# Differential attention: the two softmax halves mixed with one multiply-add and a ratio, the first half's weight applied at the copy of a head's output

## The chip, the cores and the metric

The kernel runs on one core of one Trainium2 chip. The metric is the device time of one execution in microseconds; the time before is the median of three runs. A profiled execution gives the rows that are shown here; its own time stands in the table below.

## The reference, cut to what matters

One inference step of a decoder layer, for 1024 prompt rows and 64 sample rows. Per row: a norm, one input projection, differential attention (4 heads) beside RWKV-7 time mixing (8 heads), an output projection, and then retrieval of single-neuron experts (PEER), which is where most of the memory traffic lies: for every row, 8 heads choose 16 of 16384 experts each, and each expert is two vectors of 1024 values.

The attention of a head has two score maps. Each goes through its own softmax, and the second, times a scalar `lam`, is subtracted from the first before the values are summed:

```python
s = jnp.einsum('bqhcd,bkhcd->bhcqk', q, k) * (DA_HD ** -0.5)
p = jax.nn.softmax(jnp.where(mask, s, NEG_INF), axis=-1)
a = p[:, :, 0] - lam * p[:, :, 1]
return jnp.einsum('bhqk,bkhe->bqhe', a, v)
```

After attention each head's output of 128 values is normalised (`rms_norm`) and enters the output projection. All arithmetic is float32.

## The kernel before

Rows are worked in nine tiles: eight prompt tiles of 128 rows (tiles 0 to 7) and one of 64 sample rows (tile 8). Each engine has one program, written out in order by hand; the engines meet at semaphores. Every stage (input projection `ip`, time mixing `tm`, attention `at`, output projection `op`, top-k choice `topk`) is a generator that each engine steps through, and a planner merges the stages by fixed costs (`COST`, `merged`, `pulls`), the same way on all engines. Nothing is chosen at run time: an engine that waits holds up all that stands behind it in its own order.

First comes a filling phase: the input projection of all tiles, with time mixing, attention and output projection of tiles 0 and 1, and the top-k choice of tile 0, beside it. Then comes the gather loop of 1088 slots: 128 for each prompt tile and 64 for the sample tile. In a slot:

- POOL (L1040) gathers 128 expert rows of 8 KB, 1 MB in all, into one of nine buffers (eleven at first). It waits until the weighted sum that last used the buffer is done (`v_used`).
- VectorE (L2312) multiplies the first half of the buffer with the repeated hidden rows (`hnR`) and sums.
- ScalarE applies gelu (L1738) and writes the gates into `Z` (L1744).
- PE (L1466) multiplies `Z` with the second half of the buffer into PSUM (`psO`); its last matmul raises `v_used`.

While the slots of tile t run, the steps of tile t+2's time mixing, attention and output projection are dealt out between them, and the top-k choice of tile t+1. So the attention of tiles 2 to 7 and of tile 8 lies inside the gather loop, that of tiles 0 and 1 ahead of it.

The attention of a prompt tile t (`attend`, 45 steps) has four heads of eight steps each. A head works on n = 128(t+1) keys:

- step 0, PE (L1290): the two score maps, into PSUM `B`. PE first waits until the head before was copied out (`o_copied`), since the output shares a bank.
- step 1, VectorE: for each map the causal mask (L2081), the row maximum (L2082), its negative (L2083).
- step 2, ScalarE (L1612): exponentials of both maps into `prob[:, 0]` and `prob[:, 1]`, with their row sums in `sums[:, 0:2]`.
- step 3, VectorE: reciprocals of both sums (L2087), the second times -lam (L2088; `lam[:, 3:4]` holds -lam), the second map times that (L2089), and the first map times its reciprocal plus the second map (L2090), which raises `A_ready`.
- step 4, PE (L1297): t+1 transposes of the mixed map. Step 5, ScalarE (L1617): the copy to SBUF, over `prob[:, 1]`.
- step 6, PE (L1304): t+1 matmuls with the values. Step 7, ScalarE (L1621): the copy of the head's output from PSUM to `mix`, which raises `o_copied`.

After the fourth head the squares, sums and norm of the output follow (L1630, L2100 to L2108). `few` is a small SBUF tensor that holds `sums`, `inv` and `lam`. On VectorE each `chain(...)` waits for the instruction it wraps. The sample tile has code of its own (`attend_sample`); L2120, one instruction on 128x1, stands there.

Other lines named below: L1508 copies projected columns from PSUM with a scale taken from a column `ip_r[:, 2, t]`; L1676 copies transposed rows from PSUM with no scale.

Of the kernel before, what the change touches and what calls it, by code (L numbers as in the profile page):

```python
# [21 lines left out]
ALU = mybir.AluOpType  # L22
ACT = mybir.ActivationFunctionType
# [16 lines left out]
VD = 128  # L40
# [258 lines left out]
def peer(nc, T):  # L299
# [108 lines left out]
    with ExitStack() as ctx:  # L408
# [4 lines left out]
        eps, sums, top2, mx, inv, lam = (few[:, a:b] for a, b in ((0, 2), (2, 4), (4, 6), (6, 8), (8, 12), (12, 16)))  # L413
# [74 lines left out]
        mix = m.sb("mix", [P, D])  # L488
# [76 lines left out]
        with ExitStack() as early:  # L565
            e = Mem(nc, early, "at")
            qT = e.sb("qT", [P, H, P])
            prob = e.sb("prob", [P, 2, SEQ])
# [42 lines left out]
        B = m.ps("B", [P, 4, 512])  # L611

        def sems(tag, names):
            return {n: m.sem(f"{tag}_{n}") for n in names.split()}
# [22 lines left out]
        at = sems("at", """k_in q_in v_in lam_dots lam_exp turned copied scored  # L637
            max_ready exp_done A_ready A_turned AT_ready pv_done o_copied o_squared o_sums o_root o_ready
            page_in pidx_ready sconst_in kp_turned kp_copied ATs_done ATs_copied pickw_ready oT_copied""")
# [850 lines left out]
        def _(act):  # L1490
# [108 lines left out]
            def attend(t):  # L1599
                if t == LAST:  # L1600
                    yield from attend_sample()
                    return
                for t in (t,):
                    n = (t + 1) * P
                    for k in range(AT_STEPS):
                        h, kh = (k - 7) // 8, (k - 7) % 8
                        u = t * H + h
                        if 7 <= k < 39:
                            if kh == 2:
                                for cc in range(2):  # L1610
                                    act.wait_ge(at["max_ready"], 2 * u + cc + 1)
                                    nc.scalar.activation(prob[:, cc, 0:n], B[:, 2 * cc:2 * cc + 2, :].rearrange(  # L1612
                                        "p b k -> p (b k)")[:, 0:n], ACT.Exp, bias=mx[:, cc:cc + 1],
                                        accum_out=sums[:, cc:cc + 1]).then_inc(at["exp_done"], 1)
                            if kh == 5:
                                act.wait_ge(at["A_turned"], u + 1)
                                nc.scalar.activation(AT[:, 0:n], B[:, 0:2, :].rearrange("p b k -> p (b k)")[:, 0:n],  # L1617
                                                     ACT.Copy).then_inc(at["AT_ready"], 1)
                            if kh == 7:
                                act.wait_ge(at["pv_done"], u + 1)  # L1620
                                nc.scalar.activation(mix[:, h * VD:(h + 1) * VD], B[:, 0, 0:VD], ACT.Copy).then_inc(at["o_copied"], 1)  # L1621
                        if k == 40:
                            square(t, P)
                        if k == 42:
                            root(t, P)
                        yield

            def square(t, R):
                act.wait_ge(at["o_copied"], H * min(t + 1, PT) + (1 if t == LAST else 0))
                nc.scalar.activation(at_sq[t == LAST][0:R], mix[0:R, 0:H * VD], ACT.Square).then_inc(at["o_squared"], 1)  # L1630

            def root(t, R):
                act.wait_ge(at["o_sums"], t + 1)
                nc.scalar.activation(hst[0:R, 1, :], hst[0:R, 0, :], ACT.Sqrt, bias=eps[0:R, 0:1],
                                     scale=1.0 / VD).then_inc(at["o_root"], 1)
# [129 lines left out]

            junk = psW[:, 256:512]
            run(slot, {"ip": project, "tm": mix_in_time, "at": attend, "op": project_out, "topk": topk})
            for n in range(TOTAL - ACT_LAG, TOTAL):
                gate(n)
# [4 lines left out]
        def _(dve):  # L1774
            dve.wait_ge(set_up, 7)
            dve.wait_ge(first_in, 16 * FIRST_IN)
            chain = Chain(dve, dve_chain)
# [282 lines left out]
            def attend(t):  # L2060
                if t == LAST:
                    yield from attend_sample()
                    return
                for t in (t,):
                    n = (t + 1) * P
                    for k in range(AT_STEPS):
                        if k == 5:
                            dve.wait_ge(at["turned"], 2 * t + 1)
                            nc.vector.tensor_copy(kv[:, t, 0, :], B[:, 0, :]).then_inc(at["copied"], 1)
                        if k == 6:  # L2070
                            dve.wait_ge(at["turned"], 2 * t + 2)
                            nc.vector.tensor_scalar(qT[:].rearrange("p h t -> p (h t)"), B[:, 1, :], HD ** -0.5, None,
                                                    ALU.mult).then_inc(at["copied"], 1)
                        h, kh = (k - 7) // 8, (k - 7) % 8
                        u = t * H + h
                        if 7 <= k < 39:
                            if kh == 1:
                                for cc in range(2):
                                    dve.wait_ge(at["scored"], 2 * u + cc + 1)
                                    sc_ = B[:, 2 * cc:2 * cc + 2, :].rearrange("p b k -> p (b k)")  # L2080
                                    chain(nc.vector.tensor_tensor(sc_[:, n - P:n], sc_[:, n - P:n], causal[:], ALU.add))  # L2081
                                    chain(nc.vector.reduce_max(top2[:, cc:cc + 1], sc_[:, 0:n], axis=AX_X))  # L2082
                                    nc.vector.tensor_scalar(mx[:, cc:cc + 1], top2[:, cc:cc + 1], -1.0, None,  # L2083
                                                            ALU.mult).then_inc(at["max_ready"], 1)
                            if kh == 3:
                                dve.wait_ge(at["exp_done"], 2 * u + 2)
                                chain(nc.vector.reciprocal(inv[:, 0:2], sums[:]))  # L2087
                                chain(nc.vector.tensor_tensor(inv[:, 3:4], inv[:, 1:2], lam[:, 3:4], ALU.mult))  # L2088
                                chain(nc.vector.tensor_scalar(prob[:, 1, 0:n], prob[:, 1, 0:n], inv[:, 3:4], None, ALU.mult))  # L2089
                                nc.vector.scalar_tensor_tensor(prob[:, 0, 0:n], prob[:, 0, 0:n], inv[:, 0:1], prob[:, 1, 0:n],  # L2090
                                                               ALU.mult, ALU.add).then_inc(at["A_ready"], 1)
                        if k == 41:
                            norm_sum(t, P)
                        if k == 43:
                            norm(t, P)
                        yield

            def norm_sum(t, R):
                dve.wait_ge(at["o_squared"], t + 1)
                nc.vector.reduce_sum(hst[0:R, 0, :], at_sq[t == LAST][0:R].rearrange("p (h d) -> p h d", h=H), axis=AX_X).then_inc(at["o_sums"], 1)  # L2100

            def norm(t, R):
                at_o = mix[0:R, 0:H * VD].rearrange("p (h d) -> p h d", h=H)
                dve.wait_ge(at["o_root"], t + 1)
                chain(nc.vector.reciprocal(hst[0:R, 2, :], hst[0:R, 1, :]))
                chain(nc.vector.tensor_tensor(at_o, at_o, hst[0:R, 2, :].unsqueeze(2).broadcast_to([R, H, VD]),
                                                 ALU.mult))
                nc.vector.scalar_tensor_tensor(at_o, at_o, 1.0 - LAM0,  # L2108
                                               subln[0:R].unsqueeze(1).broadcast_to([R, H, VD]), ALU.mult,
                                               ALU.mult).then_inc(at["o_ready"], 1)  # L2110
# [191 lines left out]
            def slot(n):  # L2302
# [13 lines left out]
                if t and n == begin(t) + 14:  # L2316
                    norm_y(t - 1)

            run(slot, {"ip": project, "tm": mix_in_time, "at": attend, "op": project_out, "topk": topk})
            take_out(LAST)  # L2320
            norm_y(LAST)
# [110 lines left out]
```

## Time and profile before

| | |
|---|---|
| median of 3 runs | 3935.95 us |
| the three runs | 3935.95, 3946.15, 3930.47 us |
| profiled execution, its own time | 3929.9 us |
| its span | 3928.1 us |
| mean granted TensorE clock | 0.794 of full speed |
| PE busy | 2876.3 us (73%) |
| VectorE (DVE) busy | 2599.3 us (66%) |
| ScalarE (ACT) busy | 1289.5 us (33%) |
| GpSimd (POOL) busy | 1367.6 us (35%) |
| moved by DMA | 1431.66 MB, 364 GB/s over the span |

How to read it: the span is the time from the first to the last record of the execution. Busy times are sums over the span, and engines work beside each other. Engines: PE is TensorE, DVE VectorE, ACT ScalarE, POOL GpSimd. L2089 is line 2089 of the kernel. A wait is given with what ended it, as worked out from semaphore events. DMA share is the mean busy share of the core's 16 DMA engines; it can come out slightly above 1 in a short stretch. The chain of waits is followed back from the last instruction, at each step to what released it.

### The profile page before, as it was taken

The page shows a single profiled execution, that of the slowest core. Times are in us where ns is not written, and L with a number is a line of the kernel's source. Part 1 is how long each engine was busy: PE and PEld are TensorE (multiplying, and loading weights), DVE is VectorE, ACT ScalarE, POOL GpSimd, SP SyncE. Part 2 cuts the span into 40 slices and gives each one's busy share as a digit, 9 for nine tenths or more (in the row PEclk, how much of TensorE's full clock was granted, in tenths as well). Part 3 has the DMA queues.
Part 4 walks back from the last instruction along what each step waited for, and adds up shares of the span by engine and source line. Part 5 has one row for each costly group of instructions (what it writes and reads, how often), then busy time and mean ns, then how long its engine had stood idle before and what let it go on. Part 6 is the DMA issues. An engine that isn't in the chain of part 4 may idle for free.

```text
span 3928.1 us, 54696 instructions
## 1 busy us (share of the span) xinstructions
PE 2876.3 (73%) x20366; PEld 1348.2 (34%) x20366; DVE 2599.3 (66%) x5836; ACT 1289.5 (33%) x3597; POOL 1367.6 (35%) x1190
## 2 busy tenths in 40 slices
PE   6899999775678676766766776677576758866565
PEld 3654454342224232322332243224232315521111
DVE  2422456398568948884987598768866776446954
ACT  1311211334332524342434334433433224432232
POOL 1000000244334434443444343434343456533453
PEclk9999999887787787878777777878777667777565
DMA  8534524799999999999999999999999999999998
GB/s 312 196 142 172 194 73 166 307 420 420 422 419 402 420 422 410 419 409 420 413 418 402 419 412 411 385 419 412 393 410 393 375 343 414 405 408 422 416 408 355
DMA packets 254827, 1431.66 MB, mean 364 GB/s; under 512 B 27521, under 2 KB 45457, under 8 KB 110305
## 3 DMA queue, kind: packets, MB, share of 16 engines
q0 software_dynamic: 163232, 1162.26, 72.6%
q1 hardware_dynamic: 91328, 265.89, 17.9%
q8 instruction: 161, 2.64, 0.3%
q14 instruction: 106, 0.86, 0.1%
HBM read 1373.21 MB, written 54.85 MB: 364 GB/s over the span
## 4 chain that ended last, share of the span: by engine, by line
DMA 25%; DVE 17%; PE 16%; issue 5%; POOL 1%; ACT 1%; another core or an unknown queue 0%; SPq 0%; DVEq 0%; ACTq 0%; POOLq 0%
DMA pe_buf<-in_experts,pe_idx 24%; DVE pe_buf L2312 6%; PE pe_psO L1466 4%; PE pe_psH L1448 2%; PE pe_B L1412 2%; POOL pe_buf L1040 1%; PE pe_B L1365 1%; DVE pe_few L2082 1%; PE pe_B L1111 1%; PE pe_B L1304 1%; DMA op_w<-in_w_out 1%; PE pe_B L1395 1%; DVE pe_topi L2191 0%; PE pe_B L1118 0%; PE pe_psW L1436 0%
## 5 line engine op out<-in xcount | busy, mean ns | idle before, releaser
L1040 POOL DMA_INDIRECT pe_buf<-in_experts,pe_idx x1088 | 1281.2, 1178 | 2442.9 <-PE pe_psO L1466 1637.1
L2312 DVE CUSTOM_DVE_ANT_0 pe_buf<-pe_buf,pe_hnR 128x1024 f32<-128x1024 f32 x1088 | 1316.5, 1223 | 695.0 <-DMA pe_buf<-in_experts,pe_idx 647.4
L1466 PE MATMUL pe_psO<-pe_buf,pe_Z 128*32 128x256 f32 x8704 | 843.8, 485 | 631.6 <-ACT pe_Z L1744 599.4
L1738 ACT ACTIVATE pe_gelu<-pe_dot 128x1 f32<-128x1 f32 x1088 | 219.2, 201 | 1622.7 <-DVE pe_dot L2312 1570.2
L1466 PEld LDWEIGHTS pe_psO<-pe_buf,pe_Z 128*32 128x32 f32 x8704 | 215.2, 123 | 1299.0 <-ACT pe_Z L1744 993.5
L1448 PE MATMUL pe_psH<-pe_hn,pe_pick 128*128 128x512 f32 x544 | 415.8, 856 | 44.9 <-ACT pe_hnR L1720 41.3
L1077 PE MATMUL ip_B<-ip_w,ip_xT 128*128 128x512 f32 (+1 forms) x1008 | 430.4, 577 | 16.2 <-DMA ip_w<-in_w_in 16.2
L1744 ACT ACTIVATE pe_Z<-pe_gl,pe_gelu 128x8 f32<-128x8 f32 x1088 | 327.2, 301 | 43.3 <-PE pe_psO L1466 0.4
L1412 PE MATMUL pe_B<-op_wkr,pe_mix 128*128 128x512 f32 (+1 forms) x576 | 270.0, 613 | 9.5 <-DMA op_wkr<-scratch_wk_rows 9.4
L1077 PEld LDWEIGHTS ip_B<-ip_w,ip_xT 128*128 128x128 f32 x1008 | 190.0, 194 | 211.1 <-issue 205.6
L1448 PEld LDWEIGHTS pe_psH<-pe_hn,pe_pick 128*128 128x128 f32 x544 | 108.9, 247 | 175.6 <-issue 88.8
L1720 ACT ACTIVATE pe_hnR<-pe_psH 128x512 f32<-128x512 f32 x272 | 158.6, 583 | 26.4 <-PE pe_psH L1448 24.6
L1412 PEld LDWEIGHTS pe_B<-op_wkr,pe_mix 128*128 128x128 f32 (+1 forms) x576 | 104.2, 189 | 149.8 <-issue 144.7
L1395 PE MATMUL pe_B<-op_w,op_mT 128*128 128x512 f32 (+1 forms) x288 | 145.8, 633 | 5.7 <-DMA op_w<-in_w_out 5.7
L1835 DVE TENSOR_TENSOR ip_o<-ip_o,ip_mu 128x512 f32<-128x512 f32 (+1 forms) x36 | 22.5, 625 | 160.5 <-ACT ip_o L1508 156.2
L1738 ACT ACT_TABLE_LOAD x79 | 101.4, 1283 | 1.4
L1297 PE MATMUL pe_B<-pe_ident,at_prob 128*128 128x128 f32 x144 | 37.5, 421 | 87.7 <-DVE at_prob L2090 87.7
L2312 DVE DVE_READ_ACCUMULATOR2_ANT pe_dot<- 128x1 f32 x1088 | 89.6, 82 | 0.0
L1508 ACT ACTIVATE ip_o<-ip_B,ip_r 128x512 f32<-128x512 f32 (+1 forms) x45 | 29.0, 644 | 184.5 <-PE ip_B L1077 182.3
L1192 PE MATMUL pe_B<-tm_Tt,tm_X 64*64 64x64 f32 x1312 | 86.7, 234 | 0.6 <-ACT tm_X L1578 0.6
L1262 PE MATMUL pe_B<-tm_Tn,tm_ML 64*64 64x64 f32 x1312 | 57.1, 245 | 37.6 <-DVE tm_Tt L1965 24.7
L1192 PEld LDWEIGHTS pe_B<-tm_Tt,tm_X 64*64 64x64 f32 x1312 | 79.3, 149 | 5.6 <-ACT tm_X L1578 3.5
(344 smaller groups left out, 3600.6 us busy)
## 6 DMA issues: line engine op xcount, KB each, us to landing
op_wkr<-scratch_wk_rows SPq DMA_DIRECT2D x36, 2048.0 KB
ip_w<-in_w_in SPq DMA_DIRECT2D x18, 2048.0 KB, 9.0
op_w<-in_w_out SPq DMA_DIRECT2D x9, 2560.0 KB
pe_buf<-in_experts,pe_idx POOLq DMA_INDIRECT x1088
op_w<-in_w_out SPq DMA_DIRECT2D x9, 1024.0 KB
ip_w<-in_peer_wq SPq DMA_DIRECT2D x4, 2048.0 KB, 11.2
scratch_wk_rows<-wk_wkc SPq DMA_DIRECT2D x16, 512.0 KB, 6.0
tm_ps<-scratch_moved_rows SPq DMA_DIRECT2D x8, 896.0 KB
```

The source lines that it names most:

```text
L1040: pool.indirect_dma_start(buf[b][:], None, T["experts"], bass.IndirectOffsetOnAxis(ap=idx[:, t % 2, h * NJ + j:h * NJ + j + 1], axis=0)).t ...
L1077: last = nc.tensor.matmul(unit_bank(g)[:, 0:cols_of(n)], ip_xT[:, t % MOST, k, :], ip_w[:, load % 2, k, 0:cols_of(n)], start=(k == 0), sto ...
L1192: last = nc.tensor.matmul(B[cp, bank, 256 + col:256 + col + CH], X[cp, h, :], Tt[cp, h, :], start=True, stop=True)
L1262: last = nc.tensor.matmul(B[cp, h // 4, h % 4 * CH:(h % 4 + 1) * CH], ML[cp, lv % 2, h, :], rhs, start=True, stop=True)
L1395: last = nc.tensor.matmul(B[0:R, 2 + half, :], op_mT[:, n, 0:R], w_out[:, n, half * 512:(half + 1) * 512], start=(n == 1), stop=(n == 0))
L1412: last = nc.tensor.matmul(B[0:R, n_, :], mix[:].rearrange("p (k t) -> p k t", k=KD)[:, n, 0:R], wkr[:, n_ % 2, :, n, :], start=(n == 0), s ...
L1448: nc.tensor.matmul(psH[:], pick[:].rearrange("p i k -> p (i k)"), hn[:, half * 512:(half + 1) * 512], start=True, stop=True).then_inc(f["h ...
L1466: last = nc.tensor.matmul(psO[32 * x:32 * x + 32, j // 4, :], Z[:, n % NZ, 24 - 8 * turn:56 - 8 * turn], buf[home[n]][:, D + x * QUART:D + ...
L1720: nc.scalar.activation(hnR[:, g_ % 2, half * 512:(half + 1) * 512], psH[:], ACT.Copy).then_inc(f["hnR_ready"], 1)
L1738: nc.scalar.activation(gelu[:, col:col + 1], dot[:, col:col + 1], ACT.Gelu_apprx_tanh).then_inc(f["gelu_done"], 1)
L1744: nc.scalar.activation(Z[:, n % NZ, 24:32], gl[:, n // PH % 2, h, :], ACT.Copy, scale=gelu[:, col:col + 1]).then_inc(f["Z_ready"], 1)
L2312: nc.vector.tensor_tensor_reduce(buf[b][:, 0:D], buf[b][:, 0:D], hnR[:, n // PH % 2, :], 1.0, 0.0, ALU.mult, ALU.add, dot[:, n % (NBUF + E ...
```

## The change

With p0, p1 the exponentials, s0, s1 their sums, the mixed map is p0/s0 - lam p1/s1. It is written as (1/s0) (p0 + r p1) with r = -lam s0/s1. L2088 now works out r (the reciprocal of s1, times -lam, times s0) in one instruction with two multiplications. L2089 is taken out. L2090 now takes the second map times r plus the first. The factor 1/s0 is applied where the head's output is copied from PSUM (L1621), as the scale of that copy, read from `inv[:, 0:1]`. The sample tile is as it was.

```diff
--- before.py
+++ after.py
@@ -1618,7 +1618,8 @@
                                                      ACT.Copy).then_inc(at["AT_ready"], 1)
                             if kh == 7:
                                 act.wait_ge(at["pv_done"], u + 1)
-                                nc.scalar.activation(mix[:, h * VD:(h + 1) * VD], B[:, 0, 0:VD], ACT.Copy).then_inc(at["o_copied"], 1)
+                                nc.scalar.activation(mix[:, h * VD:(h + 1) * VD], B[:, 0, 0:VD], ACT.Copy,
+                                                     scale=inv[:, 0:1]).then_inc(at["o_copied"], 1)
                         if k == 40:
                             square(t, P)
                         if k == 42:
@@ -2085,9 +2086,9 @@
                             if kh == 3:
                                 dve.wait_ge(at["exp_done"], 2 * u + 2)
                                 chain(nc.vector.reciprocal(inv[:, 0:2], sums[:]))
-                                chain(nc.vector.tensor_tensor(inv[:, 3:4], inv[:, 1:2], lam[:, 3:4], ALU.mult))
-                                chain(nc.vector.tensor_scalar(prob[:, 1, 0:n], prob[:, 1, 0:n], inv[:, 3:4], None, ALU.mult))
-                                nc.vector.scalar_tensor_tensor(prob[:, 0, 0:n], prob[:, 0, 0:n], inv[:, 0:1], prob[:, 1, 0:n],
+                                chain(nc.vector.scalar_tensor_tensor(inv[:, 3:4], inv[:, 1:2], lam[:, 3:4], sums[:, 0:1],
+                                                                     ALU.mult, ALU.mult))
+                                nc.vector.scalar_tensor_tensor(prob[:, 0, 0:n], prob[:, 1, 0:n], inv[:, 3:4], prob[:, 0, 0:n],
                                                                ALU.mult, ALU.add).then_inc(at["A_ready"], 1)
                         if k == 41:
                             norm_sum(t, P)
```

## Rows read from the trace of the kernel before

**Rows 1.** Part 2 of the page: DMA share in tenths and GB/s in 40 slices

```profile
DMA  8534524799999999999999999999999999999998
GB/s 312 196 142 172 194 73 166 307 420 420 422 419 402 420 422 410 419 409 420 413 418 402 419 412 411 385 419 412 393 410 393 375 343 414 405 408 422 416 408 355
```

**Rows 2.** Busy time by stretch, around the attention of tiles 2 to 7

```profile
core 0: us, PE busy (x) PEld busy (x) DVE busy (x) ACT busy (x) POOL busy (x), PEclk, DMA share, GB/s
925.00:980.00 55.00, 29.92 (x188) 12.07 (x188) 48.48 (x124) 28.67 (x76) 19.80 (x17) 0.69 1.02 420
1300.00:1360.00 60.00, 35.84 (x254) 16.08 (x246) 56.55 (x141) 33.68 (x87) 25.40 (x21) 0.74 1.02 420
1685.00:1740.00 55.00, 33.56 (x233) 15.02 (x233) 51.21 (x124) 31.91 (x79) 23.71 (x20) 0.75 0.99 400
2060.00:2110.00 50.00, 31.41 (x228) 15.89 (x232) 45.28 (x105) 27.18 (x68) 21.96 (x18) 0.77 0.97 381
2430.00:2490.00 60.00, 37.49 (x243) 19.03 (x243) 51.33 (x118) 31.58 (x76) 23.71 (x20) 0.75 0.91 358
2790.00:2860.00 70.00, 45.41 (x308) 23.79 (x300) 59.37 (x137) 35.92 (x81) 23.86 (x22) 0.77 0.93 368
```

**Rows 3.** Timeline of PE and POOL in tile 7: start, us, what, idle before

```profile
2830.54 1.97 PE L1297 MATMUL pe_B<-pe_ident,at_prob 128*128 128x128 f32 x8 [9.03 <-DVE at_prob L2090]
...
2832.44 1.93 PE L1466 MATMUL pe_psO<-pe_buf,pe_Z 128*32 128x256 f32 x16
...
2833.82 1.46 POOL L1040 DMA_INDIRECT pe_buf<-in_experts,pe_idx  x1 [10.27 <-PE pe_psO L1466]
```

**Rows 4.** Waits of the whole run: us in total, times, longest

```profile
PE pe_B L1297 <- DVE at_prob L2090: 87.7, 22, 9.0
```

**Rows 5.** Chain of waits around tiles 4, 5, 6 and 7: start, us, what

```profile
1689.40 0.56 DVE at_prob L2089
...
2059.35 0.63 DVE at_prob L2089
...
2432.15 0.70 DVE at_prob L2089
...
2846.17 0.77 DVE at_prob L2089
2846.93 0.02 issue
2846.96 1.30 DVE at_prob L2090
...
2848.30 1.97 PE pe_B L1297 x8
```

**Rows 6.** Busy time in the stretches of tiles 0 and 1 (columns as in rows 2)

```profile
280.00:330.00 50.00, 48.15 (x136) 21.66 (x135) 18.41 (x54) 11.27 (x31) 0.00 (x0) 1.00 0.52 190
605.00:655.00 50.00, 42.05 (x113) 19.14 (x112) 31.38 (x96) 11.14 (x28) 0.00 (x0) 0.93 0.46 169
```

**Rows 7.** Groups of instructions by line and shape: busy us, mean ns of one

```profile
L2089 DVE TENSOR_SCALAR at_prob<-at_prob,pe_few 128x128 f32<-128x128 f32 x4 | 1.1, 286 | 0.1
...
L2089 DVE TENSOR_SCALAR at_prob<-at_prob,pe_few 128x1024 f32<-128x1024 f32 x4 | 3.0, 754 | 0.1
...
L2088 DVE TENSOR_TENSOR pe_few<-pe_few 128x1 f32<-128x1 f32 x32 | 5.1, 160 | 1.1
...
L2120 DVE SCALAR_TENSOR_TENSOR at_coefl<-at_coef,pe_few 128x1 f32<-128x1 f32 x1 | 0.2, 212 | 0.0
...
L1508 ACT ACTIVATE ip_o<-ip_B,ip_r 128x512 f32<-128x512 f32 x36 | 24.7, 686 | 167.4 <-PE ip_B L1077 167.3
...
L1676 ACT ACTIVATE op_mT<-pe_B 128x512 f32<-128x512 f32 x16 | 8.9, 587 | 10.3 <-PE pe_B L1384 10.1
...
L1621 ACT ACTIVATE pe_mix<-pe_B 128x128 f32<-128x128 f32 x32 | 8.8, 275 | 60.5 <-PE pe_B L1304 58.6 <-issue 2.0
```

**Rows 8.** Timeline of tile 7: the slot's matmuls and the copy beside them

```profile
2836.89 0.64 PE L1466 MATMUL pe_psO<-pe_buf,pe_Z 128*32 128x256 f32 x8
2837.00 0.28 ACT L1621 ACTIVATE pe_mix<-pe_B 128x128 f32<-128x128 f32 x1 [2.81 <-PE pe_B L1304]
```

## Prediction

> **What bounds the kernel now.** I read the 40 slices first, then the long waits, then the stretches around each tile's attention, and last the chain of waits inside those stretches.
>
> From the ninth slice to the end the DMA engines stand at nine tenths and mostly move 402 to 422 GB/s [rows 1]. That is the gather loop: 1088 gathers of expert rows, of 1 MB each. While they run at that rate the loop can't go faster, whatever VectorE does. What can still be won is the time in which the gathers run dry, so the question is whether the removed instruction lies there.
>
> The stretches answer it [rows 2]. Around the attention of tiles 2 and 3 the DMA share is 1.02 at 420 GB/s: nothing is lost. Around tile 4 it is 400 GB/s, tile 5 381, tile 6 358, tile 7 368. Against 420 that is 55 x (1 - 400/420) = 2.6 us of lost transfer time for tile 4, and in the same way 4.6, 8.9 and 8.7 us, together 24.8 us. The reader is to see that the loss grows with the tile: a head of tile t works on 128(t+1) keys, while the slots dealt out beside it stay the same.
>
> Why the gathers run dry is seen in tile 7 [rows 3]. PE sits 9.03 us at the transposes of L1297 until VectorE has written the mixed probabilities (L2090). The weighted sum of the slot (L1466) stands behind them in PE's order; only after it is a buffer free, and POOL has by then waited 10.27 us for it. Over the whole run PE idles 87.7 us at L1297 for L2090, 22 times in 32 heads [rows 4]. VectorE is late because it works through slots, top-k and attention in one order: it is busy 59.37 of 70 us around tile 7 [rows 2].
>
> The chain of waits runs through this place. In tile 7 it goes from L2089 over L2090 to the transposes [rows 5], and the same stands in the last three heads of tiles 4, 5, 6 and 7: twelve L2089 pieces, the first at 1689.40, the last at 2846.17. The first head of each of these tiles is not on it; buffers filled ahead cover it.
>
> **The change, part by part.** *The multiply L2089 goes.* On the chain its pieces are 0.56, 0.63, 0.70 and 0.77 us in tiles 4 to 7, and the 0.02 us of issue behind each goes too [rows 5]. Three heads each: 3 x (0.56 + 0.63 + 0.70 + 0.77) + 12 x 0.02 = 8.2 us. Each tile's part (1.7 to 2.4 us) is below the transfer time lost there (2.6 to 8.9), so there is enough dry time to give back. What is late next is still VectorE: L2090 itself and the row maxima stay. Gathers that start earlier meet an engine with idle time there, and behind tile 7 they run at full rate, so the time isn't lost again nearby. For the other heads I take nothing: in tiles 2 and 3 no transfer time is lost [rows 2], and in tiles 0 and 1 PE is filled by the input projection, 48.15 of 50 and 42.05 of 50 us busy [rows 6], which covers 0.3 us of VectorE. Were every cover gone, all 32 heads would count: L2089 goes in eight equal steps from 286 to 754 ns [rows 7], 32 x 0.52 = 16.6 us, with issue 17.2.
>
> *L2088 takes a second operand.* A tensor_tensor on 128x1 takes 160 ns; the one scalar_tensor_tensor of that shape, L2120, takes 212 [rows 7]. It stays on the chain: 12 x 0.05 = 0.6 us. Bounds: nothing (the shape is the same), or all 32 heads at 0.05, 1.7 us. I take L2120, the nearest row.
>
> *L2090 swaps its two tensors.* Shape, operation, memory and engine stay, and both tensors were operands of it before: 0, and 0 at both ends.
>
> *The copy L1621 gets its scale from a column.* The trace has no such copy on 128x128. On 128x512 out of PSUM, a copy with a scale from a column (L1508) takes 686 ns, one without (L1676) 587 [rows 7]: 0.10 us. In a head of tile 7 the copy runs from 2837.00 to 2837.28 beside the slot's matmuls, which last to 2837.53 [rows 8], so 0.10 fits, and I take that for the first three heads of each tile. In a tile's last head nothing follows on PE to cover it: 4 x 0.10 = 0.4 us. Bounds: nothing, or all 32 at 0.10, 3.2 us. No table is loaded for it, since the function stays Copy. Behind the copy on ScalarE stand the next slot's gelu and gate, each 0.10 us later at worst.
>
> *Order and waits.* No wait is added. The copy now reads `inv` two steps after VectorE wrote it; the next head's reciprocal waits for exponentials that ScalarE issues behind that copy. No DMA moves, and SP and POOL issue the same.
>
> **Sum:** -8.2 + 0.6 + 0.4 = -7.2 us. The profiled execution took 3929.9 us (span 3928.1, 1.8 us around it), so it would take 3922.7. It lies 6.05 us below the median of the three runs, 3935.95; the same difference from the median gives **3928.7 us**.
>
> **The rivals.** *Transfers hide it all.* The gathers are the bound at every point and the dry time only moves: what VectorE gives back at L2089 is taken by its next late piece. For it: 402 to 422 GB/s in most slices [rows 1], and VectorE's stretches are so full that its order decides, not one instruction. Against: L2089 is on the chain in twelve heads [rows 5], and 24.8 us are missing [rows 2]. Time: 3936, no change. The Trainium skill (SBUF — State Buffer, "A bandwidth-pool intuition that's wrong") holds that HBM is almost always the end-to-end bottleneck. By that rule the whole sum would be 0; tile 3 agrees with it (420 GB/s), tile 6 does not (358).
>
> *The copy becomes the late piece; slower.* The scaled copy stands on the way from a head's output to the next head's scores (L1290 waits for it through `o_copied`), and ahead of the next slots' gelu. It decides if the gain of L2089 stays hidden and the slot's matmuls no longer cover the copy, as where they end earlier than in [rows 8]. Price: 32 x 0.10 + 32 x 0.05 = 4.9 us, 3940.9 us. Against: the copy ends 0.25 us before those matmuls do.
>
> *More than the chain shows.* Also the first heads and the early tiles count, because VectorE gives back its time to whatever stands behind. For it: VectorE is over 94% busy around tile 3 (56.55 of 60 us) [rows 2]. Time: 3935.95 - 17.2 = 3918.7. Against: tiles 2 and 3 lose no transfer time.
>
> That the multiply would still run is no rival: the line is gone and nothing takes its place.
>
> **How the numbers follow.** Forecast 0.58, hidden 0.20, copy late 0.09, more gain 0.13. The three runs of before span 15.7 us, 0.4%, so about 0.5% (19.7 us) is what a measurement can tell from no change. The most that the removal can be worth, 17.2 us, lies inside that; only the largest gain with a run on the low side passes it, 0.06. Slower by that much needs the copy's 4.9 us four times over: 0.03. So no change, 0.91. Around the forecast I allow 5 us for the runs' spread. The range takes in the hidden case and most of both outer ones: 3916 to 3942.
>
> **What would show it.** Right: no tensor_scalar on the probabilities; VectorE's busy sum down by about 16 us (16.6 less, 1.7 more at L2088); L1621 near 375 ns; L2090 unchanged; PE's idle time at L1297 down by several us; transfer rates around tiles 4 to 7 above 400, 381, 358 and 368, tile 3 unchanged at 420. Wrong: the rates as before (the gain is hidden), or L1290 waiting for L1621 more than now (the copy). A median outside 3916 to 3942, or VectorE's busy time not lower, would make the prediction wrong.

## The result, and the profile after

The changed kernel takes 3921.82 us (median, 3913.30 to 3930.40); beside it the kernel before took 3933.28 (3922.97 to 3946.15). The ratio is 0.9973 with an interval of 0.9964 to 0.9982: 10.6 us less, between 7.1 and 14.2. The profiled execution took 3917.25 us, 4.6 below its own median.

VectorE first. Groups of the changed kernel by line and shape (busy us, mean ns of one | idle before):

```profile
L1621 ACT ACTIVATE pe_mix<-pe_B,pe_few 128x128 f32<-128x128 f32 x32 | 11.7, 366 | 58.4 <-PE pe_B L1304 58.4
...
L2089 DVE SCALAR_TENSOR_TENSOR pe_few<-pe_few 128x1 f32<-128x1 f32 x32 | 7.0, 220 | 1.1
```

The multiply over the probabilities is gone, and the ratio of the weights is a small instruction of 220 ns, against 160 for the old product [rows 7]. The copy grew from 275 to 366 ns. The mix itself (L2090 before, L2091 now) kept its 26.2 us in 32 instructions. VectorE's busy sum went from 2599.3 to 2586.0 us.

Long waits of the whole run (us in total, times, longest):

```profile
PE pe_B L1297 <- DVE at_prob L2091: 77.8, 22, 8.3
```

This answers [rows 4]: as many waits, 9.9 us less in sum (a second profile of the kernel before has 87.6 us). In the timeline of tile 7 (start, us, what, idle before) the same wait and POOL's wait behind it stand as in [rows 3], each shorter by the length of one removed multiply, about 0.7 us (9.03 to 8.30, 10.27 to 9.53):

```profile
2818.23 1.97 PE L1297 MATMUL pe_B<-pe_ident,at_prob 128*128 128x128 f32 x8 [8.30 <-DVE at_prob L2091]
...
2821.51 1.46 POOL L1040 DMA_INDIRECT pe_buf<-in_experts,pe_idx  x1 [9.53 <-PE pe_psO L1466]
```

The chain of waits still runs through this place, now over the small instruction where [rows 5] had the multiply (start, us, what):

```profile
2816.64 0.23 DVE pe_few L2089
2816.87 0.03 issue
2816.89 1.30 DVE at_prob L2091
2818.19 0.04 issue
2818.23 1.97 PE pe_B L1297 x8
```

The stretches around the attention of tiles 2 to 7, moved so that the same heads lie in them as in [rows 2], with the same columns:

```profile
918.00:973.00 55.00, 29.98 (x196) 12.06 (x196) 48.26 (x126) 29.07 (x77) 20.49 (x18) 0.72 1.02 420
1288.00:1348.00 60.00, 34.03 (x214) 15.63 (x214) 52.84 (x133) 30.37 (x77) 21.79 (x19) 0.72 1.02 420
1678.00:1733.00 55.00, 33.96 (x233) 15.91 (x233) 50.56 (x121) 32.08 (x79) 23.98 (x21) 0.76 0.98 394
2053.00:2103.00 50.00, 32.23 (x234) 15.58 (x234) 45.81 (x108) 28.96 (x72) 24.65 (x19) 0.81 1.00 401
2421.00:2481.00 60.00, 37.33 (x267) 18.42 (x267) 53.50 (x126) 34.13 (x79) 25.51 (x22) 0.78 0.91 357
2779.00:2849.00 70.00, 46.34 (x324) 23.90 (x324) 59.29 (x138) 38.20 (x88) 23.93 (x23) 0.78 0.97 384
```

Worked out as in the prediction, the transfer time lost is 3.4, 2.3, 9.0 and 6.0 us in tiles 4 to 7, together 20.7 instead of 24.8. In this pair of profiles tiles 5 and 7 gained 2.3 and 2.7, and tiles 4 and 6 did not; below, other kernels show that the split over the tiles is not fixed.

The rest of the difference of the two profiles can't be put down to the change. Their spans differ by 12.6 us (3928.1 and 3915.5), and 6.1 of these are there before the first gather starts (timeline of POOL in the changed kernel; before, it starts at 745.49):

```profile
739.37 1.03 POOL L1040 DMA_INDIRECT pe_buf<-in_experts,pe_idx  x1 [655.39 <-issue]
```

In the profiles of the experiments below that start lies anywhere from 740.9 to 749.4: at 740.9 where only tiles 4 to 7 were changed, so that nothing of the change came before it, at 747.0 where tiles 0 and 1 were changed, and at 746.4 in the changed kernel once more. So it is spread between executions. From the first gather to the last, the two profiles of the changed kernel take 3143.5 and 3147.8 us, two of the kernel before 3149.9 and 3146.8. A single pair of profiles can't resolve a gain of a few us; medians of many runs must.

### The profile page after: what moved, and what is told of

Read it like the earlier page. It is cut to its first block, busy times and chain, and to the rows that moved or that the text cites. A ratio compares the mean times of both kernels' runs of the same rounds, so it can differ in the third digit from the quotient of the medians.

```text
span 3915.5 us, 54664 instructions
## 1 busy us (share of the span) xinstructions
PE 2852.9 (73%) x20366; PEld 1325.0 (34%) x20366; DVE 2586.0 (66%) x5804; ACT 1294.1 (33%) x3597; POOL 1365.1 (35%) x1190
## 4 chain that ended last, share of the span: by engine, by line
DMA 27%; DVE 17%; PE 15%; issue 3%; POOL 2%; ACT 2%; DVEq 0%; SPq 0%; ACTq 0%; POOLq 0%
DMA pe_buf<-in_experts,pe_idx 26%; DVE pe_buf L2313 6%; PE pe_psO L1466 4%; PE pe_psH L1448 2%; PE pe_B L1412 2%; POOL pe_buf L1040 1%; DMA op_w<-in_w_out 1%; PE pe_B L1365 1%; DVE pe_few L2083 1%; PE pe_B L1111 1%; PE pe_B L1304 1%; DVE pe_topi L2192 0%; PE pe_B L1118 0%; DVE pe_scores L2193 0%; PE pe_B L1297 0%
## 5 line engine op out<-in xcount | busy, mean ns | idle before, releaser
L2313 DVE CUSTOM_DVE_ANT_0 pe_buf<-pe_buf,pe_hnR 128x1024 f32<-128x1024 f32 x1088 | 1317.9, 1223 | 754.0 <-DMA pe_buf<-in_experts,pe_idx 733.9
L1077 PE MATMUL ip_B<-ip_w,ip_xT 128*128 128x512 f32 (+1 forms) x1008 | 427.6, 574 | 16.6 <-DMA ip_w<-in_w_in 16.6
L1297 PE MATMUL pe_B<-pe_ident,at_prob 128*128 128x128 f32 x144 | 37.5, 421 | 77.8 <-DVE at_prob L2091 77.8
L1111 PE MATMUL pe_B<-pe_Sp,tm_qrT 128*64 128x128 f32 x256 | 61.6, 327 | 21.4 <-DVE pe_Sp L2056 20.7
```

Source lines behind the costliest of these rows:

```text
L1077: last = nc.tensor.matmul(unit_bank(g)[:, 0:cols_of(n)], ip_xT[:, t % MOST, k, :], ip_w[:, load % 2, k, 0:cols_of(n)], start=(k == 0), sto ...
L1111: nc.tensor.matmul(B[cp, bank, pr * P:(pr + 1) * P], qrT[:, n, pr, cp], Sp[:, pr].rearrange("p k i -> p (k i)"), start=True, stop=False, s ...
L2313: nc.vector.tensor_tensor_reduce(buf[b][:, 0:D], buf[b][:, 0:D], hnR[:, n // PH % 2, :], 1.0, 0.0, ALU.mult, ALU.add, dot[:, n % (NBUF + E ...
```

## The experiments

The theory is the prediction's own: only the late tiles' multiplies count, as dry time of the gathers, and the copy costs next to nothing. Against it stand "transfers hide it all", "the copy becomes late" and "all heads count". Each ratio is to the kernel before, run beside it. None of these kernels leaves work out; the added multiplies and the added scale use a column of ones.

**The kernel before, unchanged,** to see the size of nothing.

> The kernel before, unchanged, as a second profile of the same program. Every theory expects a ratio of 1.000. What it is for: in the profile of the changed kernel the first gather starts at 739.37 us and in that of before at 745.49 us, 6.1 us apart, ahead of any stretch in which the prediction counted a gain. If the start of the first gather in this profile lies away from 745.49 by some microseconds, those 6.1 us are what two executions of one program differ by; if it lies within 1 us of it, the filling phase did gain.

Measured: 3933.89 us, ratio 1.0004 (0.9993 to 1.0016). So about 4.5 us is what such a comparison can't tell from nothing. Its profile is also a control for the dry time: around tiles 4 to 7 the gathers run at 394, 382, 359 and 364 GB/s (stretches of 55, 50, 60 and 70 us from 1685, 2060, 2430 and 2792 us), so 3.4, 4.5, 8.7 and 9.3 us are lost, together 26.0. Two profiles of one program thus differ by 1.2 us in this sum, and the 20.7 of the changed kernel lies clear of both.

**The new form in some tiles only.** Three kernels choose the old or the new three lines, and the scale of the copy, by the tile:

```diff
+ if t >= 4:      # second kernel: t < 4; third kernel: t < 2
+     chain(nc.vector.scalar_tensor_tensor(inv[:, 3:4], inv[:, 1:2], lam[:, 3:4], sums[:, 0:1], ALU.mult, ALU.mult))
...
+ else:
      chain(nc.vector.tensor_tensor(inv[:, 3:4], inv[:, 1:2], lam[:, 3:4], ALU.mult))
...
- B[:, 0, 0:VD], ACT.Copy)
+ B[:, 0, 0:VD], ACT.Copy, scale=inv[:, 0:1] if t >= 4 else 1.0)
```

Tiles 4 to 7:

> The changed form in the heads of tiles 4 to 7 alone, the form of before in tiles 0 to 3. Theory of the prediction (the gain lies where the gathers run dry): all of the gain of the full change, 7 to 11 us faster than before, ratio 0.9972 to 0.9982. Rival (VectorE's time counts in every head): half of the removed time or a little more, since tiles 4 to 7 hold 10.5 of the 16.6 us: ratio about 0.9983. Rival (the gain comes from the filling phase): 1.000.

Tiles 0 to 3:

> The changed form in the heads of tiles 0 to 3 alone, the form of before in tiles 4 to 7. Theory of the prediction: no change, ratio 0.9995 to 1.0005 (removed: 6.2 us of VectorE's time, all of it covered). Rival (VectorE's time counts in every head): 4 to 6 us faster, ratio 0.9985 to 0.9990. Rival (filling phase): the whole 10 us, ratio 0.9973.

Tiles 0 and 1:

> The changed form in the heads of tiles 0 and 1 alone, which lie ahead of the gather loop. Theory of the prediction: no change, ratio 0.9995 to 1.0005, and the first gather starts within the spread of the kernel before. Rival (filling phase): the first gather starts about 6 us earlier than in the kernel before, ratio 0.9985.

Measured: 3925.14 us, 0.9985 (0.9974 to 0.9995) for the late tiles, so -5.9 us; 3930.38, 0.9997 (0.9987 to 1.0006) for the early four; 3931.82, 0.9996 (0.9985 to 1.0007) for the first two. Only the late tiles show a gain. It is a little smaller than the 0.9972 to 0.9982 expected, and as near to the 0.9983 of the rival "every head counts"; its interval, -10.2 to -2.0 us, holds both, so this run alone doesn't choose between them. That the early tiles are worth nothing at all isn't shown: the intervals reach down to -5.1 us for tiles 0 to 3 and to -5.9 for tiles 0 and 1.

The stretches around tiles 4 to 7 in the kernel with the new form there alone:

```profile
1685.00:1740.00 55.00, 36.63 (x251) 17.18 (x252) 49.46 (x121) 29.12 (x78) 25.70 (x22) 0.78 0.99 401
2060.00:2110.00 50.00, 31.23 (x245) 14.41 (x244) 44.73 (x109) 27.05 (x67) 27.32 (x22) 0.83 1.00 403
2430.00:2490.00 60.00, 37.89 (x267) 18.87 (x267) 52.67 (x126) 31.63 (x78) 25.83 (x21) 0.80 0.99 394
2790.00:2860.00 70.00, 45.75 (x324) 24.32 (x324) 61.48 (x142) 39.10 (x89) 25.50 (x24) 0.81 0.94 373
```

They lose 2.5, 2.0, 3.7 and 7.8 us, together 16.0: here tile 6 has the largest fall, 5.2 us. But just ahead of it, between the attention of tiles 5 and 6, this kernel lost 7.5 us more than the kernel before (last section), so a part of that may have moved and not been won. In the kernel with the new form in tiles 0 to 3 alone, whose late tiles are those of before, tile 4 runs at 416 GB/s and tile 5 at 367, so 0.5 and 6.3 us are lost where [rows 2] give 2.6 and 4.6: loss moves from one tile to the next, while the sum stays (24.6, with 362 and 363 GB/s in tiles 6 and 7). So the sum over the four tiles says more than a single tile, and is itself good to some us.

**The scaled copy alone,** on the kernel before:

```diff
- B[:, 0, 0:VD], ACT.Copy)
+ B[:, 0, 0:VD], ACT.Copy, scale=ones[:, 0:1])
```

> The kernel before with one edit: the copy of a head's output takes a scale from a column of ones, nothing is removed. It prices the added term alone. Theory of the prediction: 0.09 to 0.10 us more for each copy, hidden beside the slot's matmuls in most heads, together 0.4 us, ratio 0.9995 to 1.0006. Rival (the copy becomes the late piece): 3 us, ratio 1.0008 or more, and the scores' matmuls wait longer for the copy.

Measured: 3931.46 us against 3931.86, ratio 0.9997 (0.9986 to 1.0009), with the copy at 366 ns. The 32 x 0.09 us cost nothing that can be measured, but the interval's upper end, 3.5 us, doesn't exclude the 3 us of the rival. What speaks against it is in the profile: L1290 waits 4.1 us in sum for the copy, against 3.9 and 4.2 in the two profiles of before, and the stretches of tiles 4 to 7 lose 24.5 us (396, 388, 357 and 369 GB/s in the stretches of [rows 2]), no more than before.

**More multiplies,** to see the same wait from the other side. First one more in all 32 heads, then two more in tiles 4 to 7, then two more in tiles 0 to 3:

```diff
  chain(nc.vector.tensor_scalar(prob[:, 1, 0:n], prob[:, 1, 0:n], inv[:, 3:4], None, ALU.mult))
+ for _ in range(2 if t >= 4 else 0):   # or once in all heads; or 2 if t < 4
+     chain(nc.vector.tensor_scalar(prob[:, 1, 0:n], prob[:, 1, 0:n], ones[:, 0:1], None, ALU.mult))
```

One more in all heads:

> The kernel before with a second multiply of the same shape (by a column of ones) in all 32 heads: the removed cost doubled. Theory of the prediction (only the heads of tiles 4 to 7 count, there one for one): 8 to 11 us slower, ratio 1.0021 to 1.0028. Rival (every head counts): 17 us, ratio 1.0043. Rival (the transfers hide it all): 1.000.

Measured: 3935.71 us, ratio 1.0012 (1.0003 to 1.0021): 4.7 us more, which is less than the 8 to 11 expected; the interval goes from 1.2 to 8.3. Its profile agrees with the smaller size: tiles 4 to 7 run at 396, 364, 356 and 353 GB/s (55 us from 1685, 55 from 2060, 60 from 2432 and 70 from 2795) and lose 30.8 us, 6.0 more than in [rows 2].

Two more in tiles 4 to 7:

> The kernel before with two more multiplies in the heads of tiles 4 to 7 alone: 2 x 10.5 = 21 us of VectorE's time. Theory of the prediction: the chain of each tile holds three of its four heads and now, with less in hand, the fourth too, so 16 to 21 us slower, ratio 1.0042 to 1.0054. Rival (transfers hide it, or the gain came from elsewhere): under 5 us, ratio below 1.0013.

Measured: 3948.22 us, 1.0042 (1.0028 to 1.0055): 16.5 us more (11.0 to 21.6), at the low end of what the theory said. The stretches of this kernel show where they are (tiles 3 to 7, columns as above):

```profile
1305.00:1365.00 60.00, 35.58 (x246) 16.09 (x246) 56.56 (x141) 34.10 (x89) 25.67 (x22) 0.74 1.02 420
1690.00:1748.00 58.00, 33.48 (x233) 15.35 (x233) 53.77 (x127) 31.79 (x78) 23.11 (x20) 0.74 0.94 373
2065.00:2123.00 58.00, 33.03 (x224) 17.05 (x224) 50.94 (x118) 29.02 (x72) 21.55 (x19) 0.73 0.90 356
2440.00:2504.00 64.00, 37.18 (x255) 18.51 (x259) 56.47 (x128) 31.10 (x75) 22.48 (x19) 0.75 0.85 339
2805.00:2877.00 72.00, 43.48 (x300) 22.95 (x300) 63.36 (x142) 34.51 (x78) 23.93 (x21) 0.76 0.87 345
```

Tile 3, where nothing was added, stays at 420 GB/s. Tiles 4 to 7 now lose 6.5, 8.8, 12.3 and 12.9 us (the first is 58 x (1 - 373/420)), together 40.5 instead of 24.8: 15.7 more, against 16.5 more on the clock of the run. The transposes' wait grew with it, from 87.7 us [rows 4]:

```profile
PE pe_B L1297 <- DVE at_prob L2092: 107.3, 26, 10.6
```

This is the clearest evidence for the mechanism: of 21 us of VectorE's work added in the late heads 16.5 turn into time, by way of dry gathers.

Another explanation would be that the multiply held up the gathers' issue on POOL while it ran. In the trace of the kernel before, one of the 32 multiplies overlaps a gather instruction of POOL, by 0.44 us; that is too little for the gain.

Two more in tiles 0 to 3:

> The kernel before with two more multiplies in the heads of tiles 0 to 3 alone: 2 x 6.2 = 12.4 us of VectorE's time. Theory of the prediction: covered by the projection in tiles 0 and 1 and by filled buffers in tiles 2 and 3, so 0 to 3 us slower, ratio 1.0000 to 1.0008. Rival (every head counts): 12 us, ratio 1.0032.

Measured: 3934.86 us, ratio 1.0013 (1.0003 to 1.0022): 5 us more (1.2 to 8.7) for 12.4 us of added work. The theory had 0 to 3; the median lies beyond that, the interval holds a part of it. Stretches of this kernel, tiles 3 and 5:

```profile
1303.00:1369.00 66.00, 37.31 (x256) 16.42 (x256) 61.65 (x157) 36.04 (x90) 27.95 (x23) 0.74 1.01 412
...
2061.00:2113.00 52.00, 30.77 (x224) 15.33 (x224) 46.95 (x110) 29.08 (x70) 21.24 (x18) 0.79 0.93 365
```

Tile 3 falls from 420 to 412 GB/s, 1.3 us lost: its cover holds for what is there but is thin. Tile 5, with nothing added, has 365 instead of 381 (6.8 us lost, 4.6 before). This needs no late effect of the added work: tile 4 loses only 0.7 here (415 GB/s), so tiles 4 and 5 together lose 7.5 us against 7.2, and the same shift stood above in the kernel whose early tiles had less work. Where the rest of the 5 us lies isn't shown.

**The changed kernel once more,** beside further versions:

> The changed kernel once more, on this chip beside the runs of before and beside the next two kernels. Ratio 0.9964 to 0.9982 expected by every theory; its profile shows how far the start of the first gather and the dry time of each stretch vary between executions of one program.

Measured: 3925.29 us, ratio 0.998 (0.997 to 0.999), so -7.9 us. The long wait is 77.4 us (22 times, longest 8.3), as in the first profile. Its stretches of tiles 4 to 7:

```profile
1685.00:1740.00 55.00, 34.07 (x233) 16.05 (x233) 50.41 (x121) 32.06 (x79) 23.83 (x21) 0.76 0.98 396
2060.00:2110.00 50.00, 32.19 (x234) 15.60 (x234) 45.78 (x108) 28.96 (x72) 24.61 (x19) 0.81 1.00 408
2428.00:2488.00 60.00, 38.18 (x267) 18.59 (x267) 53.12 (x125) 33.78 (x78) 24.79 (x22) 0.76 0.91 351
2793.00:2863.00 70.00, 45.78 (x324) 24.34 (x324) 61.49 (x141) 39.04 (x91) 25.82 (x24) 0.81 0.95 379
```

They lose 3.1, 1.4, 9.9 and 6.8 us, together 21.2. So the sum repeats, 21.2 after 20.7, and here the split over the tiles does too.

**Another instruction off the same path.** The negation behind each row maximum (L2083 of before, 64 times) falls away if the scores are computed negated and the row minimum is taken:

```diff
- B[:, 1, :], HD ** -0.5, None,
+ B[:, 1, :], -HD ** -0.5, None,
...
- chain(nc.vector.reduce_max(top2[:, cc:cc + 1], sc_[:, 0:n], axis=AX_X))
- nc.vector.tensor_scalar(mx[:, cc:cc + 1], top2[:, cc:cc + 1], -1.0, None, ALU.mult).then_inc(at["max_ready"], 1)
+ nc.vector.tensor_reduce(mx[:, cc:cc + 1], sc_[:, 0:n], AX_X, ALU.min).then_inc(at["max_ready"], 1)
...
- ACT.Exp, bias=mx[:, cc:cc + 1],
+ ACT.Exp, bias=mx[:, cc:cc + 1], scale=-1.0,
...
- a["causal"] = np.where(at[None, :] <= at[:, None], 0.0, NEG).astype(np.float32)
+ a["causal"] = np.where(at[None, :] <= at[:, None], 0.0, -NEG).astype(np.float32)
```

> The changed kernel with one more VectorE instruction gone for each score map: the scores are scaled by the negative factor, the mask is added with the opposite sign, the row reduction takes a minimum and so gives the negated maximum directly, and the negation on 128x1 goes (0.15 us and 0.03 us behind it, two for each head; in tiles 4 to 7 5.8 us in all, in tiles 0 to 3 as much again). Theory of the prediction (VectorE's time counts in the heads of tiles 4 to 7, early tiles hardly): 3 to 6 us below the changed kernel, ratio to before 0.9955 to 0.9972. Rival (VectorE's time no longer counts, since L2089 was the last that did): as the changed kernel, 0.9973.

Measured: 3917.65 us, ratio 0.9965 (0.9956 to 0.9975), on top of the change; 7.6 us below the changed kernel beside it (3925.29), more than the 3 to 6 expected, though the two intervals still touch (0.9975 here, 0.9970 there). The long wait is shorter again:

```profile
PE pe_B L1297 <- DVE at_prob L2089: 73.8, 21, 7.9
```

**More slots beside the late heads,** by the planner's costs, on the changed kernel; then both together:

```diff
+ COST_AT = {4: 1.5, 5: 1.6, 6: 1.8, 7: 1.9}
...
- costs += [COST_LAST_AT if item == ("at", LAST) else COST[item[0]]] * steps_of(item)
+ costs += [COST_LAST_AT if item == ("at", LAST) else COST_AT.get(item[1], COST["at"]) if item[0] == "at"
+           else COST[item[0]]] * steps_of(item)
```

> The changed kernel with the attention steps of tiles 4, 5, 6, 7 planned at costs 1.5, 1.6, 1.8, 1.9 in place of 1.3, so that they are dealt out over more slots; no instruction is added or removed. Theory of the prediction (the gathers run dry because too few slots stand beside a late tile's heads): the transfer rate in those stretches rises, some of the 20 us or so that are still lost there comes back, 5 to 12 us below the changed kernel, ratio to before 0.9943 to 0.9960. Rival (the loss only moves to the time mixing and projection, which get fewer slots): the same or slower than the changed kernel, 0.9970 or more.

> The changed kernel with both edits, the row minimum without the negation and the attention steps of tiles 4 to 7 over more slots. The two took 0.8 per mille each from the changed kernel's 0.9973 alone (0.9965 and 0.9965). If they draw on different dry time, the ratio to before is about 0.9957; if they draw on the same (once the steps have more slots, VectorE's time hides again), it stays at 0.9965.

Measured: 3921.32 us, 0.9965 (0.9953 to 0.9978) with the slots alone, 3917.29 us, 0.9962 (0.9949 to 0.9976) with both. The slots' median is 4.0 us below that of the changed kernel beside it, which their interval can't separate from it; 5 to 12 were expected. Both together, in five runs, can't choose between the two values expected for them, and aren't shown to be ahead of the row minimum alone.

The trace of the kernel with more slots says why so little came of it. First the stretch of tile 6's attention, then the one ahead of tile 5's, from the end of tile 4's (time mixing and projections):

```profile
2400.00:2476.00 76.00, 49.61 (x352) 24.25 (x352) 67.80 (x164) 41.44 (x100) 31.60 (x28) 0.75 1.02 420
1741.00:2036.00 295.00, 215.18 (x1786) 95.70 (x1786) 206.51 (x444) 98.65 (x294) 113.71 (x97) 0.80 1.00 406
```

and the latter in the kernel before:

```profile
1741.00:2034.00 293.00, 214.47 (x1814) 96.93 (x1806) 210.86 (x454) 100.01 (x301) 118.04 (x100) 0.79 1.01 417
```

Around all four late tiles the gathers now run at 420 or 421 GB/s: the dry time there is gone. But in the four stretches ahead of them they fall to 410, 406, 413 and 405 GB/s, where the kernel before has 417, 417, 415 and 417: 31.9 us are lost there in place of 9.7. So the loss moved to the time mixing and projections, as the rival had it. PE's wait for the mixed map did not shorten (80.3 us in sum, 77.8 in the changed kernel): it costs time only where the filled buffers don't cover it.

## Why the prediction came out as it did

*What bounds it: dry gathers around late heads.* Shown for work that comes or goes there. The late tiles alone gave -5.9 us, two more multiplies there +16.5, with 15.7 us of new dry time in just those stretches. The lost transfer time follows VectorE's work in the late heads: 24.8 and 26.0 us in the two profiles of before, 20.7, 21.2 and 16.0 with the multiply gone, 30.8 with one more in all heads, 40.5 with two more. That dry time won there stays won isn't general: with more slots it came back ahead of each tile.

*Twelve L2089 pieces, 8.2 us.* This is the term that carries the result, and the count under it was misread. The chain of before holds fourteen L2089 pieces, not twelve: in tiles 5 and 6 the first head's is on it too. Of the fourteen, eleven lead over L2090 to the transposes; behind 2042.70, 2093.33 and 2414.98 the chain goes on with VectorE's own next work.

```profile
2042.70 0.63 DVE at_prob L2089
...
2414.98 0.70 DVE at_prob L2089
```

By the same working that is 3 x 0.56 + 4 x 0.63 + 4 x 0.70 + 3 x 0.77 + 14 x 0.02 = 9.6 us, and the sum -8.5 in place of -7.2. Measured were -10.6 (-7.1 to -14.2) and -7.9 (-4 to -12). Both intervals hold either sum, so the size isn't shown wrong. In the profiles the dry time fell by 3.6 to 5.3 us in the changed kernel and by 8.8 to 10.0 with the new form in the late tiles alone, a part of which may have moved; that is on both sides of the term. What the prediction had wrong besides is the even share: it gave each of tiles 4 to 7 its own 1.7 to 2.4 us, and both profiles of the changed kernel show tiles 5 and 7 with all of it. As loss moves between neighbouring tiles where the late code is the same, it stays open whether tiles 4 and 6 gain nothing in every execution.

*Behind tile 7 the gathers run at full rate.* A misreading of [rows 1]: the slices from 2946 to 3240 us have 393, 375 and 343 GB/s, among the lowest of the loop. Over these 294 us the rate is 370, so 35 us are lost there, more than around tiles 4 to 7 together. The changed kernel has 370 there too (2940 to 3234 us), so this cost the forecast nothing, but the largest dry stretch was overlooked.

*The time, 3928.7, and the range.* Measured were 3921.82. Of the 6.9 us between, 2.7 are the median of before, which went from 3935.95 over three runs to 3933.28 over fourteen. The range, 3916 to 3942, held the hidden case as well, so that the time lies in it says little for the mechanism; the experiments do. "No change, 0.91" rested on 0.5% as what a measurement can tell; with fourteen runs of each kernel the interval is 0.09% to either side, and the gain stands clear of nothing.

*The other heads at nothing.* The new form in tiles 0 to 3 gave -1.2 us (-5.1 to +2.4), an interval that holds nothing and also a gain of some us. As a rule it was too strict: with 12.4 us more work there the run took 5 us longer (1.2 to 8.7), and tile 3 began to lose transfer time. 420 GB/s told that nothing was lost, not how much cover was left.

*L2088 as a scalar_tensor_tensor, 0.05 us more.* Measured 220 against 160 ns, 0.06.

*L2090 swapped, 0.* Measured 26.2 us in both profiles.

*The copy, 0.10 us more and 0.4 us in the sum.* 366 ns against the forecast 375. The 0.4 us of the last heads is too small to show: the scaled copy alone changed the time by a ratio of 0.9997 (0.9986 to 1.0009). The wait of L1290 for the copy, one of the signs named for being wrong, did grow, from 3.9 to 4.7 us in sum, against 9.9 us less at L1297. The Trainium skill (ScalarE: Activation LUTs, "What ACT_TABLE_LOAD costs") has an added cost of about 93 ns for each operand that is a column of 128 values; the trace agrees, with 366 - 275 = 91.

*VectorE's busy sum, about 16 us less.* It fell by 13.3. The two terms given for it, 16.6 less and 1.7 more, already make 14.9, so "about 16" was loose; the small instruction took 0.2 us more in 32 heads than that, and L2312, which the change doesn't touch, 1.4 more (1316.5 to 1317.9).

*Rates in the late tiles above 400, 381, 358 and 368.* Right for tiles 5 and 7, wrong for 4 and 6 (394 and 357). Tile 3 stayed at 420 as said.

*The rivals.* "Transfers hide it all" is out: a ratio of 0.9973, and 1.0042 for more work in the same place. The Trainium skill (SBUF — State Buffer, "A bandwidth-pool intuition that's wrong") states that HBM, and not SBUF, is almost always the end-to-end bottleneck; taken as a bound on the whole kernel, this would make the removal worth nothing. The trace agrees in tile 3 (420 GB/s) and not in the late tiles (357 GB/s around tile 6). "The copy becomes late; slower" is out by the result itself, which is faster; that the copy took a part of the gain, up to 3.5 us, is not excluded by its own experiment. "All heads count", 17.2 us, lies beyond the interval of 7.1 to 14.2, and one more multiply in all heads cost 4.7 us. A mixture, late heads in full and a little of the early ones, is not excluded: the numbers can't separate some 5 us.

That an added multiply in all heads costs 4.7 us (1 to 8) where the removed one gave 7.9 and 10.6 is not explained. The intervals overlap between 7.1 and 8.3, so it may be nothing.

## What to carry to other kernels

In a kernel whose transfers run at full rate most of the time, price an instruction of another engine only where the rate falls: (1 - rate / full rate) x length of the stretch is the most that can be won there, and in this kernel work added in those stretches came back as time, 16.5 us for 21. Look at the neighbouring stretches too: with more slots beside the late heads the loss around them went to nothing, and the stretches ahead of them lost 22 us more. Elsewhere it is free only as long as the cover lasts, and a full rate doesn't say how much of it is left; an added instruction does. A gain of a quarter per cent isn't to be read from two profiles: repeat the kernel before as its own control, and compare medians of ten runs and more.

## What was not expected of the hardware

TensorE's granted clock in the time-mixing work between the attention of tiles 5 and 6 differs between the profiles of two kernels, though no instruction there was changed. In the kernel before (stretches of 10 us, columns as above):

```profile
2345.00:2355.00 10.00, 10.00 (x62) 5.26 (x65) 9.37 (x24) 2.13 (x8) 2.67 (x2) 0.53 1.02 420
2355.00:2365.00 10.00, 8.62 (x118) 5.82 (x110) 6.71 (x18) 2.44 (x9) 4.37 (x4) 0.98 1.01 420
2365.00:2375.00 10.00, 10.00 (x70) 4.75 (x70) 9.61 (x17) 5.05 (x16) 4.06 (x3) 0.68 0.95 378
2375.00:2385.00 10.00, 6.49 (x102) 4.47 (x100) 5.45 (x16) 0.85 (x4) 4.97 (x5) 1.00 0.99 387
```

and in the kernel with the new form in tiles 4 to 7:

```profile
2343.00:2353.00 10.00, 10.00 (x64) 4.71 (x64) 8.22 (x20) 4.05 (x14) 4.07 (x4) 0.50 1.01 406
2353.00:2363.00 10.00, 9.48 (x85) 6.60 (x83) 3.40 (x10) 0.50 (x2) 1.60 (x3) 0.50 0.70 283
2363.00:2373.00 10.00, 10.00 (x68) 5.28 (x66) 9.83 (x18) 3.61 (x11) 2.75 (x3) 0.65 0.60 222
2373.00:2383.00 10.00, 7.32 (x106) 4.68 (x104) 5.17 (x17) 1.85 (x7) 6.48 (x6) 1.00 0.97 376
```

PE is busy 10.00 of 10 us at about 0.50, the level of 1.2 GHz, in the first stretch of both. In the one the clock then goes to 0.98, the level of 2.4 GHz, and the gathers stay at 420 GB/s; in the other it stays at 0.50 for another 10 us, PE issues 85 matmuls instead of 118, and the gathers fall to 283 and 222 GB/s. The four stretches lose 1.8 us of transfer time in the one and 9.3 in the other (10 x (1 - 406/420) = 0.3, then 3.3, 4.7 and 1.0). So 7.5 us more were lost beside the longer stretch at the low level, as much as the change was forecast to bring. That the clock is the cause is argued from PE being busy all the while, not shown; what decides at which point the clock rises was not tried.
